# Cached-key logits of a hybrid decoder layer: queries stationary in 8-column blocks, keys streaming

## The chip, the cores and the metric

The kernel runs on one core of a Trainium2 chip. The metric is the device time of one execution in microseconds (us), smaller being better. TensorE (PE in the views) takes a matrix product in two records: a weight load (PEld), which puts the stationary operand into the array, and the product itself, which streams the moving operand through it. VectorE is DVE, ScalarE is ACT, GpSimd is POOL, and SP is the engine that issues nearly all transfers.

## The reference

One layer of a hybrid trunk is applied to a prompt of 1024 tokens and to 8 samples of 4 new tokens each (32 sample rows). The part that the change touches is the samples' attention over cached keys:

```python
for g in range(N_GROUPS):                       # 3 head groups of 4 heads, head width 128
    k_all = concatenate([buf[:, :, 0], kg])     # cached keys, then the new ones
    idx = n_buf + arange(t)[:, None] - dil * arange(win // dil + 1)[None, :]
    logits = einsum('bthd,btkhd->bthk', q, k_all[:, idx]) * ATT_SCALE + bias.T
    probs, lse = _softmax_lse(where(valid, logits, NEG_INF))
```

Because of the dilation (1, 4, 16), a sample row sees its own 128 cached keys: in group 0 the four rows of a sample share one block of 128 keys (8 blocks), in group 1 each row has its own (32 blocks), in group 2 two rows share one (16 blocks).

## The kernel before

After a prologue (norm, tables), the attention runs as 12 steps, one for each head j and group g, group fastest: step s has g = s % 3. PE works on two things at once, in an order written out by hand in the function `body` of `tensor`: `project(nxt, i)` makes one third of a q, k or v product of the next step (24 products of 352 columns, fp32r, line 1191), for i = 0 to 8, and between these stands the attention work of the current step: the transposes of v (lines 1212, 1214), the logits of the prompt (`logits`, 1229), the transposes of the probabilities (`transpose_probs`, 1261, 1256) and the products with v (`values`, 1270). After the 12 steps come the output products, the recurrent branch and a multi-layer perceptron, which the change does not touch.

`cached_logits(s, pc)` is the piece in question. For pc = 0 to 3, at i = 2 to 5, it takes a quarter of the step's key blocks, which lie in `kcache` with the head width on the partitions. For each block it loads the 128 keys as stationary operand and streams the 1, 2 or 4 query columns that need them, into columns of `pLT` (keys on the partitions, 32 sample rows as columns). A plain fp32 product is carried out in two passes, each with a weight load and a product, so a block leaves two of each in the trace: 16 loads for a piece in group 1, 8 in group 2, 4 in group 0. At i = 5 ACT copies `pLT` to `lt_s` (line 884). At i = 6 the last `logits` call multiplies the samples' queries with their new keys (line 1224) and transposes `lt_s` into rows (line 1225); DVE then takes the bias and the maximum.

On the other engines: ACT makes w_hi (line 795) and POOL w_lo (line 783) of each weight block; DVE makes maxima, scales the probabilities (line 993), which PE's transposes wait for, and in group 1 of heads 1 to 3 it also weighs and adds the head before (`weigh`, `combine`, lines 1094 to 1108), at i = 3 and 4.

Of the kernel before, what the change touches and what calls it, by code (L numbers as in the profile page):

```python
# [29 lines left out]
P = 128  # L30
D = 1024
KD = D // P
NP_ = 1024
DB, DS = 8, 4
NS = DB * DS
# [168 lines left out]
def prologue(nc, ctx, a, shared):  # L204
# [40 lines left out]
    def sync(sp):  # L245
        def load_w(b):
            sp.dma_start(w_raw[:, b], a["w_qkv"][b]).then_inc(S[f"w{b}_loaded"], 16)

        def store_pe(m):
            sp.wait_ge(S["pev"], m + 1)  # L250
            sp.dma_start(pe_dram[m], stage[:, m % 2]).then_inc(S[f"pe{m % 2}_stored"], 16)

        def expand(g):

            for h in range(HG):
                row = bias_dram[g, h]
# [12 lines left out]
        load_w(0)  # L269
        load_w(1)  # L270
        sp.dma_start(shared["gqk"][:], a["g_qk"]).then_inc(S["once"], 16)
        sp.dma_start(shared["same_seq"][:], a["same_seq"]).then_inc(S["once"], 16)
        for g in range(NG):
            sp.wait_ge(S["bias_copied"], 2 * (g + 1))
            sp.dma_start(bias_dram[g], brow[:, g, :]).then_inc(S["bias_stored"], 16)
        store_pe(0)
        store_pe(1)
        sp.wait_ge(x_loaded[KD - 1], 16)
        sp.wait_ge(S["bias_stored"], 16 * NG)
        for g in range(NG):  # L280
            expand(g)
            store_pe(2 * g + 2)
            store_pe(2 * g + 3)
# [181 lines left out]
def attention(nc, ctx, a, shared):  # L465
# [32 lines left out]
    lt_s = alloc("lt_s", [P, NS])  # L498
    L = alloc("L", [P, 2, 2, 2 * P])
    pt = alloc("pt", [P, 4, P])  # L500
    vals = alloc("vals", [P, NS])
# [19 lines left out]
    att_raw = nc.alloc_sbuf_tensor_at("att_raw", [P, HG, T], F32, offset=lo_at)  # L521
    att_lo = nc.alloc_sbuf_tensor_at("att_lo", [P, HG, T], F32R, offset=lo_at)
    shared.update(att_hi=att_hi, att_lo=att_lo, lo_at=lo_at, hi_at=hi_at, o_at=o_at, e_at=e_at, gqk=gqk, same_seq=same_seq,
                  m_all=m_all, s_all=s_all, L=L)
    assert hi_at - lo_at >= 4 * HG * T

    S = shared["S"]
    for n in ("w0_loaded w1_loaded whi wlo bias_loaded kc0_loaded kc1_loaded vc_loaded k_stored v_stored lse_stored e_loaded "
              "att_stored att_loaded att_hi att_lo once init2 initp proj sq_done ssum ln_done rs_done normed ones_done sq_hi_done sq_lo_done v_out vt_psum vt_done ga_out "
              "s_psum newb max_done nmax_done exp_done rcp_done p_norm pt_psum pt_ready o_psum o_ready new_used lt_ready "  # L530
              "kc_used lns lse_done lse_psum lse_copied mix_loaded mix_max sub ex mix_sum rec mixed mix_stored prod comb_a "
              "comb").split():
        S[n] = sem("at_" + n)

    earlier = {"probs_stored": ("once", 32), "probs_loaded": ("wp_lo", PKD), "vals_prod": ("p_hi", PKD), "vals_sum": ("wp_hi", PKD),
               "vals_done": ("sq_x", KD)}
    S.update({n: S[old] for n, (old, count) in earlier.items()})

# [84 lines left out]
    pLT, pSS, pLSE = pX[:, 0:NS], pX[0:NS, P:2 * P + NS], pX[0:NG * SLOTS, 384:512]  # L623

    def sync(sp):
        def load_w(b):
# [151 lines left out]
    def gpsimd(pool):  # L778

        def split_lo(b):  # L780
            pool.wait_ge(S["whi"], b + 1)
            nk = KD if b < NQ else HG
            pool.tensor_tensor(w_lo[:, b % 2, 0:nk], w_raw[:, b % 2, 0:nk], w_hi[:, b % 2, 0:nk].bitcast(F32), ALU.subtract).then_inc(S["wlo"], 1)  # L783

        def body(cur, nxt, i):
            if i % 3 == 0:
                split_lo(3 * nxt + i // 3 + 1)
        walk(body)

    def scalar(act):  # L790
# [67 lines left out]
        def body(cur, nxt, i):  # L858
# [16 lines left out]
            if cur is not None:  # L875
                j, g = divmod(cur, NG)
                if cur == NSTEP and i in (4, 5, 6):
                    split_head(i - 4)
                if core and 0 <= i - 2 < PAIRS:
                    exps(cur, i - 2)  # L880
                if core and i == 5:
                    act.wait_ge(S["kc_used"], 4 * (cur + 1))
                    wait(act, "s_psum", PAIRS * cur)
                    act.activation(lt_s[0:CK[g]], pLT[0:CK[g]], ACT.Copy).then_inc(S["lt_ready"], 1)
                if g == 0 and j and i == 0:
                    log_sums(j - 1)
                if g == 0 and j and i == 6:
                    weights(j - 1)
# [27 lines left out]
    def vector(dve):  # L916
# [240 lines left out]
                        combine(j - 1, 1)  # L1157

        dve.wait_ge(S["initp"], 3)
        wait(dve, "once", 16 * 2)  # L1160
# [7 lines left out]
    def tensor(pe):  # L1168
# [48 lines left out]
        def logits(s, p):  # L1217
# [4 lines left out]
            if p == PAIRS - 1:  # L1222
                pe.wait_ge(S["lt_ready"], s + 1)
                pe.matmul(pSS[:, 0:NS], q[:, NP_:T], k[:, NP_:T], start=True, stop=True)
                ins = pe.transpose(pSS[:, NS:NS + CK[g]], lt_s[0:CK[g], :], ident[0:CK[g], 0:CK[g]])
            else:
                for x, u in enumerate(pair_units(p)):
                    first, nb = keys(g, u)
                    ins = pe.matmul(pS[:, x * 256:x * 256 + nb * P], q[:, u * P:(u + 1) * P],  # L1229
                                    k[:, first * P:(first + nb) * P], start=True, stop=True)  # L1230
            ins.then_inc(S["s_psum"], 1)

        def cached_logits(s, pc):
# [7 lines left out]
            n = CSLOT[g] // 4  # L1241
            w = 8 // n
            for c in range(n):
                at = 8 * pc + c * w
                ins = pe.matmul(pLT[0:CK[g], at:at + w], kc[:, pc % 2, c, 0:CK[g]], qkt[s % 2][:, 0, NP_ + at:NP_ + at + w],  # L1245
                                start=True, stop=True)
            ins.then_inc(S["kc_used"], 1)

        def transpose_probs(s, p):
# [1363 lines left out]
def layout(i):  # L2613
# [5 lines left out]
    out["rel_bias"], out["bias_sel"] = i["rel_bias"], bias_selection()  # L2619
    of = np.arange(NS) // DS  # L2620
    out["same_seq"] = np.where(of[:, None] == of[None, :], 0, NEG).astype(np.float32)
    w_in = i["w_in"][0]
    att = 3 * NG * HG * HD
    qkv = w_in[:, :att].reshape(KD, P, 3, NG, HG, HD)
# [52 lines left out]
```

## Time and profile before

| what | value |
|---|---|
| time, median of 3 runs | 2085.67 us (2081.07 to 2087.2) |
| span of the profiled execution | 2086.8 us |
| PE busy | 2035.7 us (98%) |
| weight loads busy | 2001.3 us (96%) |
| DVE, ACT, POOL busy | 1178.7, 883.0, 778.5 us |
| loads of cached keys (line 1245) | 448 |

The profiled execution has its span as its only time in the views; it lies 1.1 us above the median of the runs and between the lowest and the highest. A record of a product starts when it is handed to the array and ends when its result is written, so that records overlap: what counts for pace is the distance from start to start, or from end to end.

### The profile page before, as it was taken

The numbers are of one execution on the slowest core, as the hardware profiler recorded it, in microseconds if no ns is written. First come the engines' busy times: TensorE is split into PE (matmuls) and PEld (weight loads), VectorE is DVE, ScalarE is ACT, GpSimd is POOL, SyncE is SP. The second block draws the span as 40 slices with busy tenths as digits, with TensorE's granted clock in tenths as the row PEclk, the third lists the DMA queues.
The fourth block names the chain that finished last, engine by engine and source line by source line (L and its number), as shares of the span: only waits on it lengthen the run. The fifth ranks groups of instructions, "written<-read, shape, count | busy, mean of one in ns | idle before, by whom it ended". The sixth has DMA issues, their size and how long they took to land.

```text
span 2086.8 us, 35359 instructions
## 1 busy us (share of the span) xinstructions
PE 2035.7 (98%) x14064; PEld 2001.3 (96%) x14064; DVE 1178.7 (56%) x1811; ACT 883.0 (42%) x1581; POOL 778.5 (37%) x594
## 2 busy tenths in 40 slices
PE   8999999999999999999999999999999899999998
PEld 6999999999999999999999999999999899999998
DVE  7433555555664532777712434767676667776654
ACT  6444444444433332666711234434344544444531
POOL 0111111111111122222222134555555799999830
PEclk9999999999999999999999999999999999999999
DMA  8124334344344422111111133243444654444132
GB/s 289 54 83 158 124 117 175 129 117 178 105 147 156 110 65 69 46 40 45 41 52 51 52 124 114 103 155 141 143 152 164 219 166 155 155 145 145 59 137 83
DMA packets 99670, 248.44 MB, mean 119 GB/s; under 512 B 22683, under 2 KB 35335, under 8 KB 97427
## 3 DMA queue, kind: packets, MB, share of 16 engines
q1 hardware_dynamic: 99508, 246.20, 35.7%
q8 instruction: 112, 1.84, 0.4%
q14 instruction: 50, 0.41, 0.1%
HBM read 193.65 MB, written 54.87 MB: 119 GB/s over the span
## 4 chain that ended last, share of the span: by engine, by line
PE 82%; POOL 5%; DVE 4%; issue 3%; ACT 3%; DMA 2%; SPq 0%; ACTq 0%; POOLq 0%; DVEq 0%
PE ps L1778 27%; PE ps L1832 25%; PE ps L1191 22%; POOL dn_lo L2226 3%; PE ps L1270 1%; PE ps L1245 1%; PE ps L1229 1%; DMA dn_raw<-w_ds 1%; PE ps L1261 1%; PE ps L1859 1%; PE ps L1202 1%; PE ps L1212 1%; PE ps L1203 0%; PE ps L1849 0%; POOL w_lo L2208 0%
## 5 line engine op out<-in xcount | busy, mean ns | idle before, releaser
L1191 PE MATMUL ps<-act_lo,w_hi 128*128 128x352 f32 x1056 | 352.3, 334 | 1.3 <-ACT pe_stage L312 1.3
L1191 PE MATMUL ps<-act_hi,w_lo 128*128 128x352 f32 x1056 | 341.5, 323 | 0.0
L1191 PE MATMUL ps<-act_hi,w_hi 128*128 128x352 f32 x1056 | 340.8, 323 | 0.0
L783 POOL TENSOR_TENSOR w_lo<-w_raw,w_hi 128x1024 fp32r<-128x1024 f32 (+1 forms) x44 | 107.2, 2437 | 608.3 <-ACT w_hi L795 608.3
L2208 POOL TENSOR_TENSOR w_lo<-w_raw,w_hi 128x1024 fp32r<-128x1024 f32 (+1 forms) x54 | 133.3, 2469 | 377.2 <-ACT w_hi L1894 377.2
L1191 PEld LDWEIGHTS ps<-act_lo,w_hi 128*128 128x128 f32 x1056 | 200.0, 189 | 2.6 <-ACT pe_stage L312 1.6
L1191 PEld LDWEIGHTS ps<-act_hi,w_hi 128*128 128x128 f32 x1056 | 200.5, 190 | 0.1
L1191 PEld LDWEIGHTS ps<-act_hi,w_lo 128*128 128x128 f32 x1056 | 199.6, 189 | 0.0
L1832 PE MATMUL ps<-op_lo,dn_hi 128*128 128x264 f32 x896 | 185.0, 288 | 14.8 <-POOL dn_lo L2226 8.1
L1832 PE MATMUL ps<-op_lo,up_hi 128*128 128x264 f32 x896 | 183.6, 286 | 4.9 <-issue 3.9
L2379 DVE TENSOR_TENSOR x_res<-x_res,ps 128x528 f32<-128x528 f32 x208 | 141.6, 699 | 75.9 <-PE ps L1832 74.7
L1832 PE MATMUL ps<-op_hi,dn_lo 128*128 128x264 f32 x896 | 183.0, 286 | 0.0
L1832 PE MATMUL ps<-op_hi,dn_hi 128*128 128x264 f32 x896 | 182.6, 285 | 0.0
L1832 PE MATMUL ps<-op_hi,up_lo 128*128 128x264 f32 x896 | 182.3, 285 | 0.0
L1832 PE MATMUL ps<-op_hi,up_hi 128*128 128x264 f32 x896 | 182.2, 285 | 0.0
L1778 PE MATMUL ps<-act_lo,w_hi 128*128 128x352 f32 x768 | 167.1, 326 | 3.5 <-POOL w_lo L2208 3.5
L1778 PE MATMUL ps<-act_hi,w_lo 128*128 128x352 f32 x768 | 166.0, 323 | 0.0
L1778 PE MATMUL ps<-act_hi,w_hi 128*128 128x352 f32 x768 | 165.7, 324 | 0.0
L2226 POOL TENSOR_TENSOR up_lo<-up_raw,up_hi 128x512 fp32r<-128x512 f32 x80 | 124.3, 1555 | 103.0 <-ACT up_hi L2014 103.0
L2226 POOL TENSOR_TENSOR dn_lo<-dn_raw,dn_hi 128x256 fp32r<-128x256 f32 x160 | 157.3, 1004 | 13.9 <-ACT dn_hi L2014 13.1
L1832 PEld LDWEIGHTS ps<-op_lo,dn_hi 128*128 128x128 f32 x896 | 139.8, 190 | 18.1 <-POOL dn_lo L2226 10.6
L1832 PEld LDWEIGHTS ps<-op_lo,up_hi 128*128 128x128 f32 x896 | 139.6, 190 | 5.4 <-issue 5.3
(319 smaller groups left out, 4404.3 us busy)
## 6 DMA issues: line engine op xcount, KB each, us to landing
hid_raw<-hid_dram SPq DMA_DIRECT2D x56, 528.0 KB, 4.0
w_raw<-w_qkv SPq DMA_DIRECT2D x36, 512.0 KB, 4.9
hid_dram<-hid_stage SPq DMA_DIRECT2D x16, 1056.0 KB, 5.0
probs_bc<-probs_dram SPq DMA_DIRECT2D x8, 2048.0 KB, 9.7
up_raw<-w_us SPq DMA_DIRECT2D x32, 512.0 KB, 6.5
dn_raw<-w_ds SPq DMA_DIRECT2D x64, 256.0 KB, 4.0
hid_dram<-hid_stage SPq DMA_DIRECT2D x16, 792.0 KB, 3.5
kcache<-kc SPq DMA_DIRECT2D x16, 512.0 KB, 4.2
```

The source lines that it names most:

```text
L783: pool.tensor_tensor(w_lo[:, b % 2, 0:nk], w_raw[:, b % 2, 0:nk], w_hi[:, b % 2, 0:nk].bitcast(F32), ALU.subtract).then_inc(S["wlo"], 1)
L1191: ins = pe.matmul(pj[c][:, 0:CH], w[:, b % 2, k], x[:, k, c * CH:(c + 1) * CH], start=k == 0 and x is act_lo, stop=k == KD - 1 and w is w_lo)
L1202: pe.matmul(pN[:, 0:CH], ones_r[:], sq_lo[:, n % 2], start=True, stop=False)
L1212: ins = pe.transpose(pPT[:, x * P:(x + 1) * P], vT[:, u * P:(u + 1) * P], ident[:])
L1229: ins = pe.matmul(pS[:, x * 256:x * 256 + nb * P], q[:, u * P:(u + 1) * P], k[:, first * P:(first + nb) * P], start=True, stop=True)
L1245: ins = pe.matmul(pLT[0:CK[g], at:at + w], kc[:, pc % 2, c, 0:CK[g]], qkt[s % 2][:, 0, NP_ + at:NP_ + at + w], start=True, stop=True)
L1261: ins = pe.transpose(pPT[:, at * P:(at + 1) * P], L[:, p % 2, x, b * P:(b + 1) * P], ident[:])
L1778: ins = pe.matmul(ps[s][:, c, 0:CH], w[:, k], at, start=k == 0 and x is lo, stop=k == nk - 1 and w is wlo)
L1832: ins = pe.matmul(out[:, q], w[:, k], x[:, at + k, q * QT:(q + 1) * QT], start=m in (1, 2, 7) and k == 0 and x is ol[o], stop=k == nk - 1 ...
L2208: pool.tensor_tensor(wlo[:, 0:nk], w_raw[:, s, 0:nk], whi[:, 0:nk].bitcast(F32), ALU.subtract).then_inc(S["wlo"], 1)
L2226: pool.tensor_tensor(lo, src, hi.bitcast(F32), ALU.subtract).then_inc(S["wlo_p"], 1)
L2379: dve.tensor_tensor(dst, dst, chain(r, m), ALU.add).then_inc(S[f"e{m}"], 1)
```

## The change

The roles are swapped. The queries of a block stand still, the 128 cached keys stream. POOL writes the queries of a step into a tile `q_spread` of zeros so that each block has 8 columns of its own: the block's 1, 2 or 4 queries at their place, zeros elsewhere. The block's product then goes to 8 partitions of `pLT`, at partition 0, 32, 64 or 96 by turns (four column parts of the array, each 32 columns wide); blocks that share a part add up, since the zeros leave the other rows alone. ACT copies four strips of 8 partitions instead of one of 32 columns, and a product with a 0/1 matrix `fold`, which a new transfer loads once, gathers the strips into 32 rows where the transpose stood.

```diff
+        sp.dma_start(shared["fold"][:], a["fold"]).then_inc(S["once"], 16)
...
+    def rounds(g):
+        return CSLOT[g] // 4
+
+    def spread_at(g, slot):
+        t, j = divmod(slot, 4)
+        at = QW * (rounds(g) * j + t)
+        return qd[:, at:at + QW]
...
+        def spread_queries(s):
+            g = s % NG
+            w, n = per_slot(g), rounds(g)
+            wait(pool, "kc_used", 4 * s)
+            pool.memset(qd[:], 0.0).then_inc(S["spread"], 1)
+            pool.wait_ge(S["spread"], 2 * s + 1)
+            pool.wait_ge(S["normed"], 6 * (s + 1))
+            q = qkt[s % 2][:, 0, NP_:T].rearrange("p (t j x) -> p t j x", t=n, j=4)
+            pool.tensor_copy(spread_places(g), q).then_inc(S["spread"], 1)
...
-                    act.activation(lt_s[0:CK[g]], pLT[0:CK[g]], ACT.Copy).then_inc(S["lt_ready"], 1)
+                    act.wait_ge(S["lt_zero"], 1)
+                    for c in range(4):
+                        own = slice(32 * c, 32 * c + QW)
+                        ins = act.activation(lt_s[own], pLT[own], ACT.Copy)
+                    ins.then_inc(S["lt_ready"], 1)
...
-                ins = pe.transpose(pSS[:, NS:NS + CK[g]], lt_s[0:CK[g], :], ident[0:CK[g], 0:CK[g]])
+                ins = pe.matmul(pSS[:, NS:NS + P], fold[:, g], lt_s[:], start=True, stop=True)
...
+                pe.wait_ge(S["spread"], 2 * (s + 1))
...
             for c in range(n):
-                at = 8 * pc + c * w
-                ins = pe.matmul(pLT[0:CK[g], at:at + w], kc[:, pc % 2, c, 0:CK[g]], qkt[s % 2][:, 0, NP_ + at:NP_ + at + w],
-                                start=True, stop=True)
+                t, col = divmod(n * pc + c, 4)
+                ins = pe.matmul(pLT[32 * col:32 * col + QW], spread_at(g, n * pc + c), kc[:, pc % 2, c], start=t == 0,
+                                stop=t == n - 1, skip_group_check=True)
```

PE's own list keeps its length and its order. Here is the second piece (i = 3) of step 1, a step of group 1, on PE before; the figures are output partitions by moving columns:

```order
L1191 MATMUL ps<-act_hi,w_lo 128x352
L1245 MATMUL ps<-qkt_72,kcache 128x1 [waits at_kc1_loaded]
L1245 MATMUL ps<-qkt_72,kcache 128x1 x7
L1229 MATMUL ps<-qkt_72 128x128 [waits at_max_done]
L1229 MATMUL ps<-qkt_72 128x256
```

And the same place on PE with the change:

```order
L1231 MATMUL ps<-act_hi,w_lo 128x352
L1285 MATMUL ps<-kcache,q_spread 8x128 [waits at_kc1_loaded]
L1285 MATMUL ps<-kcache,q_spread 8x128 x7
L1269 MATMUL ps<-qkt_72 128x128 [waits at_max_done]
L1269 MATMUL ps<-qkt_72 128x256
```

Eight products of one moving column onto 128 partitions have become eight of 128 moving columns onto 8 partitions, between the same neighbours, which both use the whole array.

The last logits of that step (i = 6) on PE, before:

```order
L1191 MATMUL ps<-act_hi,w_lo 128x352
L1224 MATMUL ps<-qkt_72 32x32 [waits at_lt_ready,at_max_done]
L1225 MATMUL ps<-ident,lt_s 32x128
L1261 MATMUL ps<-ident,L 128x128 [waits at_vt_done,at_pt_ready,at_p_norm]
L1261 MATMUL ps<-ident,L 128x128 x2
```

And with the change:

```order
L1231 MATMUL ps<-act_hi,w_lo 128x352
L1264 MATMUL ps<-qkt_72 32x32 [waits at_lt_ready,at_max_done]
L1265 MATMUL ps<-lt_s,fold 32x128
L1301 MATMUL ps<-ident,L 128x128 [waits at_vt_done,at_pt_ready,at_p_norm]
L1301 MATMUL ps<-ident,L 128x128 x2
```

The transpose has become a product of fold (32 columns) with lt_s, at the same place.

On POOL the new work of each step stands between the splits of two weight blocks (w_lo), here with the change, from the start of step 0:

```order
L805 TENSOR_TENSOR w_lo<-w_raw,w_hi 128x1024 [waits at_whi] x4
L812 MEMSET q_spread 128x256
L816 COPY q_spread<-qkt_71 128x2x4x4 [waits at_normed,at_spread]
L805 TENSOR_TENSOR w_lo<-w_raw,w_hi 128x1024 [waits at_whi] x3
L812 MEMSET q_spread 128x256 [waits at_kc_used]
L816 COPY q_spread<-qkt_72 128x8x4 [waits at_normed,at_spread]
```

Before, the splits of w_lo followed one another with nothing between them; now two instructions come after the first split of each step.

## Rows read from the trace of the kernel before

**Rows 1.** The page, part 1: busy us, share of the span, instructions.

```profile
PE 2035.7 (98%) x14064; PEld 2001.3 (96%) x14064; DVE 1178.7 (56%) x1811; ACT 883.0 (42%) x1581; POOL 778.5 (37%) x594
```

**Rows 2.** Busy time by stretch of the attention: engines, granted clock, DMA share, GB/s.

```profile
62.00:154.00 92.00, 92.00 (x605) 90.66 (x604) 34.88 (x105) 39.45 (x86) 14.36 (x6) 1.00 0.21 64
154.00:157.50 3.50, 3.50 (x13) 3.50 (x13) 1.85 (x9) 2.70 (x9) 0.00 (x0) 0.51 0.74 242
...
457.80:461.30 3.50, 3.50 (x14) 3.50 (x13) 1.75 (x8) 2.89 (x9) 0.00 (x0) 0.51 0.76 289
```

**Rows 3.** Instructions on tile kcache: count, duration min/median/max in ns, forms.

```profile
L1245 PEld LDWEIGHTS ps<-qkt,kcache x448: 187/192/192, 100.9 to 677.4; 128*128 128x128 f32 x150
L1245 PE MATMUL ps<-qkt,kcache x448: 166/250/253, 101.0 to 677.4; 128*128 128x1 f32 x85, 128*128 128x2 f32 x43, 128*128 128x4 f32 x22
```

**Rows 4.** Timeline of weight loads, a piece of group 1: start us, us, merged.

```profile
303.22 1.86 PEld L1245 LDWEIGHTS ps<-qkt,kcache 128*128 128x128 f32 x16
305.00 0.30 PEld L1229 LDWEIGHTS ps<-qkt 128*128 128x128 f32 x2
```

**Rows 5.** Groups of PE instructions from 75 to 720 us: busy us, mean ns.

```profile
L1261 PE MATMUL ps<-ident,L 128*128 128x128 f32 x140 | 23.3, 274 | 1.4 <-DVE L L993 1.2
```

**Rows 6.** Timeline of products at the last logits of step 1.

```profile
181.47 0.32 PE L1191 MATMUL ps<-act_hi,w_hi 128*128 128x352 f32 x1
181.63 0.32 PE L1191 MATMUL ps<-act_hi,w_lo 128*128 128x352 f32 x1
181.88 0.25 PE L1224 MATMUL ps<-qkt 128*32 128x32 f32 x2
182.06 0.28 PE L1225 MATMUL ps<-ident,lt_s 128*32 128x128 f32 x1
182.18 0.49 PE L1261 MATMUL ps<-ident,L 128*128 128x128 f32 x3
```

**Rows 7.** Timeline of the weight loads there; in brackets the idle time before.

```profile
181.88 0.14 PEld L1224 LDWEIGHTS ps<-qkt 128*32 128x32 f32 x2 [0.22 <-issue]
```

**Rows 8.** Timeline of products at the samples' product with v, step 2.

```profile
238.91 0.40 PE L1281 MATMUL ps<-pt,v_tok 32*128 32x32 f32 x2
239.25 0.43 PE L1191 MATMUL ps<-act_lo,w_hi 128*128 128x352 f32 x1
239.51 0.32 PE L1191 MATMUL ps<-act_hi,w_hi 128*128 128x352 f32 x1
```

**Rows 9.** Timeline of all engines at i = 4 of step 4 (group 1).

```profile
319.37 0.55 DVE L993 TENSOR_SCALAR L<-L,rsum 128x128 f32<-128x128 f32 x2
...
319.98 0.31 PEld L1261 LDWEIGHTS ps<-ident,L 128*128 128x128 f32 x3 [0.45 <-DVE L L993]
```

**Rows 10.** Timeline of DVE at i = 5 of that step.

```profile
326.65 0.55 DVE L993 TENSOR_SCALAR L<-L,rsum 128x128 f32<-128x128 f32 x2
```

**Rows 11.** Timeline of PE there.

```profile
327.90 0.49 PE L1261 MATMUL ps<-ident,L 128*128 128x128 f32 x3
```

**Rows 12.** Timeline of ACT at i = 5 of step 1.

```profile
178.62 0.17 ACT L884 ACTIVATE lt_s<-ps 128x32 f32<-128x32 f32 x1
```

**Rows 13.** Timeline of POOL in step 3 (current group 0).

```profile
240.51 2.39 POOL L783 TENSOR_TENSOR w_lo<-w_raw,w_hi 128x1024 fp32r<-128x1024 f32 x1 [8.95 <-ACT w_hi L795]
259.53 2.37 POOL L783 TENSOR_TENSOR w_lo<-w_raw,w_hi 128x1024 fp32r<-128x1024 f32 x1 [16.64 <-ACT w_hi L795]
```

**Rows 14.** Timeline of PE, first piece of step 3.

```profile
253.29 0.51 PE L1245 MATMUL ps<-qkt,kcache 128*128 128x4 f32 x4
```

**Rows 15.** Groups of POOL instructions: busy us, mean ns.

```profile
L2214 POOL COPY tmp<-tmp 128x1056 f32<-128x1056 f32 x1 | 1.1, 1070 | 8.5 <-ACT tmp L1991 8.5
...
L289 POOL MEMSET ones<- 128x128 f32 x1 | 0.2, 204 | 0.1
```

**Rows 16.** Timeline of PE where the granted clock fell.

```profile
154.35 0.49 PE L1191 MATMUL ps<-act_hi,w_lo 128*128 128x352 f32 x1
154.65 0.49 PE L1191 MATMUL ps<-act_lo,w_hi 128*128 128x352 f32 x1
```

More of the change, by code:

```diff
@@ L497, in attention @@
     same_seq = alloc("same_seq", [NS, NS])
-    lt_s = alloc("lt_s", [P, NS])
+    qd = alloc("q_spread", [P, 256])
+    fold = alloc("fold", [P, NG, NS])
+    lt_s = alloc("lt_s", [P, P])
     L = alloc("L", [P, 2, 2, 2 * P])
@@ L523, in attention @@
     shared.update(att_hi=att_hi, att_lo=att_lo, lo_at=lo_at, hi_at=hi_at, o_at=o_at, e_at=e_at, gqk=gqk, same_seq=same_seq,
-                  m_all=m_all, s_all=s_all, L=L)
+                  m_all=m_all, s_all=s_all, L=L, fold=fold)
     assert hi_at - lo_at >= 4 * HG * T
@@ L530, in attention @@
               "s_psum newb max_done nmax_done exp_done rcp_done p_norm pt_psum pt_ready o_psum o_ready new_used lt_ready "
-              "kc_used lns lse_done lse_psum lse_copied mix_loaded mix_max sub ex mix_sum rec mixed mix_stored prod comb_a "
+              "kc_used spread lt_zero lns lse_done lse_psum lse_copied mix_loaded mix_max sub ex mix_sum rec mixed mix_stored prod comb_a "
               "comb").split():
         S[n] = sem("at_" + n)
-    earlier = {"probs_stored": ("once", 32), "probs_loaded": ("wp_lo", PKD), "vals_prod": ("p_hi", PKD), "vals_sum": ("wp_hi", PKD),
+    earlier = {"probs_stored": ("once", 48), "probs_loaded": ("wp_lo", PKD), "vals_prod": ("p_hi", PKD), "vals_sum": ("wp_hi", PKD),
                "vals_done": ("sq_x", KD)}
@@ L622, in attention, with per_slot, spread_places @@
     pO, pX = (shared["pair"][:, c] for c in range(2))
-    pLT, pSS, pLSE = pX[:, 0:NS], pX[0:NS, P:2 * P + NS], pX[0:NG * SLOTS, 384:512]
+    pLT, pSS, pLSE = pX[:, 0:P], pX[0:NS, P:2 * P + NS], pX[0:NG * SLOTS, 384:512]
+    QW = 8
+    def per_slot(g):
+        return NS // CSLOT[g]
+    def rounds(g):
[4 more added lines that the diff above has]
+        return qd[:, at:at + QW]
+    def spread_places(g):
+        w, n = per_slot(g), rounds(g)
+        at = qd[:]
+        return bass.AP(at.tensor, at.offset, [[256, P], [QW + w, n], [QW * n, 4], [1, w]])
     def sync(sp):
@@ L783, in split_lo @@
             pool.tensor_tensor(w_lo[:, b % 2, 0:nk], w_raw[:, b % 2, 0:nk], w_hi[:, b % 2, 0:nk].bitcast(F32), ALU.subtract).then_inc(S["wlo"], 1)
+        def spread_queries(s):
+            g = s % NG
+            w, n = per_slot(g), rounds(g)
+            wait(pool, "kc_used", 4 * s)
[4 more added lines that the diff above has]
+            pool.tensor_copy(spread_places(g), q).then_inc(S["spread"], 1)
         def body(cur, nxt, i):
@@ L787, in body @@
                 split_lo(3 * nxt + i // 3 + 1)
+            if i == 0 and cur is not None and cur < NSTEP:
+                spread_queries(cur)
+        pool.memset(lt_s[:], 0.0).then_inc(S["lt_zero"], 1)
         walk(body)
@@ L1159, in vector @@
         dve.wait_ge(S["initp"], 3)
-        wait(dve, "once", 16 * 2)
+        wait(dve, "once", 16 * 3)
         dve.tensor_scalar(gqk[:, 0:1], gqk[:, 0:1], SCALE, None, ALU.mult).then_inc(S["init2"], 1)
@@ L1240, in cached_logits @@
                 wait(pe, "lse_copied", j)
[L1241 to L1242 removed]
+                pe.wait_ge(S["spread"], 2 * (s + 1))
+            n = rounds(g)
             for c in range(n):
[L1244 to L1246 removed]
+                t, col = divmod(n * pc + c, 4)
+                ins = pe.matmul(pLT[32 * col:32 * col + QW], spread_at(g, n * pc + c), kc[:, pc % 2, c], start=t == 0,
+                                stop=t == n - 1, skip_group_check=True)
             ins.then_inc(S["kc_used"], 1)
@@ L2621, in layout @@
     out["same_seq"] = np.where(of[:, None] == of[None, :], 0, NEG).astype(np.float32)
+    fold = np.zeros((P, NG, NS), np.float32)
+    for g in range(NG):
+        w = NS // CSLOT[g]
+        for s in range(NS):
+            t, col = divmod(s // w, 4)
+            fold[32 * col + w * t + s % w, g, s] = 1.0
+    out["fold"] = fold
     w_in = i["w_in"][0]
```

## The prediction

> **What bounds the kernel now.** I read the page's busy shares first: PE is busy for 2035.7 of 2086.8 us, and no other engine for more than 56% [rows 1]. Then the attention by stretches, since the change lies there alone: from 62 to 154 us PE is busy for 92.00 of 92.00 us, DVE for 35, ACT for 39, POOL for 14 [rows 2]. So in these steps every nanosecond that PE's list grows or shrinks by goes to the end, unless another engine is then late. Last I asked for the tile of the cached keys: 448 loads of 128 columns and 448 products of 1, 2 or 4 columns, from 100.9 to 677.4 us, with no wait named [rows 3].
>
> **What the old pieces cost.** In a piece of group 1, 16 loads take 1.86 us together and one lasts 0.19, so they start (1.86 - 0.19) / 15 = 0.111 us apart; the next load, at 305.00, follows at the same pace [rows 3, 4]. The 4 columns or fewer stream inside that time. So the piece costs loads times 0.111: 0.44 us in group 0 (4 loads), 1.78 in group 1 (16), 0.89 in group 2 (8). There are 16 pieces of each group: 49.8 us in all.
>
> **What a streaming pass costs.** The new pass streams 128 fp32 columns. The nearest row is the transpose of 128 fp32 columns: three of them take 0.49 us, one 0.274, so they stand (0.49 - 0.274) / 2 = 0.108 us apart [rows 5, 6]; I take 0.109. A pass alone is therefore as dear as the load that it replaces. All gain must come from products that run beside each other on different column parts, and no row of this trace shows two products streaming at once.
>
> **What a piece costs at its ends.** The trace does show the array being cut: line 1224 uses 32 of its columns, line 1281 32 of its rows. Going in: products of 352 columns start 0.16 us apart, so the next would have started at 181.79; instead line 1224's load starts at 181.88, after 0.22 us in which the load side waited for nothing that is shown [rows 6, 7]. From end to end it is the same: the product before ends at 181.95, the two passes of 32 columns at 182.13, where two streams of 0.027 (a quarter of 0.109 each) would have taken until 182.01. Entry costs 0.12 us. Coming out: line 1281 ends at 239.31, the next product of 352 columns at 239.68, 0.36 later instead of 0.16 [rows 8]: its load could not run ahead. Exit costs 0.20 us. A piece stands between whole-array work on both sides, also at i = 2, because line 1214's transpose shows no such gap, nor does 1225's towards 1261 [rows 6]; so each of the 48 pieces pays 0.32 us, 15.4 us in all.
>
> **How far passes overlap.** Each block leaves two passes, one behind the other on the same column part. The second must wait until the first has streamed; the first pass of the next block, on another part, can start with it. If products start in program order, a block thus costs one pass instead of two, and the piece one pass more at its end. The page "TensorE: Matmul & The Clock Gate" of the Trainium skill (Part 3, The mechanism) states that products keep program order in start and end; no run here shows it for column parts.
>
> A rule that speaks against the change stands in the same place of that page: a weight load overlaps a product in flight only when the row groups differ, and all column parts here share theirs. The row shows otherwise for line 1224: the two loads of 32 columns take 0.14 us together and 0.108 each, so the second starts 0.03 after the first, while the first product still streams [rows 7]. By the row the loads are hidden; by the rule each would add its time, which would put the sum up by the 5.8 us below at least.
>
> **The sum with pairs overlapping** (per piece, with 0.32 for the ends):
> - group 0, 2 blocks: 3 x 0.109 + 0.32 = 0.65 for 0.44, +0.20; 16 pieces +3.2 us
> - group 1, 8 blocks: 9 x 0.109 + 0.32 = 1.30 for 1.78, -0.48; 16 pieces -7.6 us
> - group 2, 4 blocks: 5 x 0.109 + 0.32 = 0.87 for 0.89, -0.02; 16 pieces -0.4 us
> - the gather: before, from 1224's end (182.13) to the first transpose of 1261 (182.18 + 0.27 = 182.45) 0.32 us; now two passes, the exit and that transpose, 0.22 + 0.20 + 0.11 = 0.53; 12 times +0.2, +2.4 us
> - DVE gives a part back. In group 1 of heads 1 to 3 its weighing of the head before lies between the maxima of i = 3 and the scaled probabilities of i = 4, and PE already waits for these at 319.98 (load side idle for 0.45) [rows 9]. What the piece of i = 4 saves there becomes waiting: 3 x 0.45, +1.3 us. One slot later the probabilities are ready at 327.20, PE comes at 327.90 [rows 10, 11], so 0.7 us of cover is left and that gain stays.
> - a load of 8 columns between blocks: hidden it costs nothing; wholly exposed at line 1224's 0.026 per block it costs 224 x 0.026 = 5.8 us. As 8 columns are a quarter of 32 I take a quarter, +1.5 us.
>
> Sum: 3.2 - 7.6 - 0.4 + 2.4 + 1.3 + 1.5 = +0.4 us, with bounds -1.1 and +4.7 from the last term.
>
> **Edits costed at nothing.** POOL's zeroing (256 columns; 0.20 us for 128) and copy (at most the 1.07 of 1056 columns) take 1.5 us at most [rows 15]; they stand after the split of 240.51, over at 242.90, and PE's first piece comes at 253.29 [rows 13, 14]: 10.4 us of cover, and the next split is at 259.53. ACT's four strips instead of one copy (0.17 us) add 0.5 to 1.0 us; the copy is done at 178.79, line 1224 needs it at 181.88 [rows 6, 12], so 3.1 us of cover; without it, 12 x 1.0 = 12 us. `fold` (48 KB, once) at that stretch's 64 GB/s is 0.75 us [rows 2], in the prologue, and first needed after the first piece at 100.9 [rows 3].
>
> So the profiled execution would go from 2086.8 to 2087.2. The median of the runs lies 1.1 us lower; from it I forecast 2086.1, which is no change: 0.3% (6.3 us) is about what a measurement of this kernel can tell.
>
> **The rivals.**
>
> *No overlap, slower.* If the column parts stream one after the other (one reading path for the moving keys is enough for that), a pass costs 0.109 each: group 0 0.44 + 0.32 for 0.44, +0.31; group 1 1.74 + 0.32 for 1.78, +0.29; group 2 0.87 + 0.32 for 0.89, +0.30; 48 x 0.30 = 14.4, with the gather +16.8 us: 2102.5. With loads exposed too, 448 x 0.026 = 11.6 more: 2114. For it: no row shows overlap. Against it: the loads in line 1224 do run beside a product. It decides once fewer than about half of the blocks overlap (each that does not costs 0.109; 6.3 us is 58 of 224).
>
> *Four at a time, faster.* If a waiting second pass does not hold up the next block, a part carries n/2 passes: group 0 0.22 + 0.32 (+0.10), group 1 0.44 + 0.32 (-1.02), group 2 0.22 + 0.32 (-0.35); 16 x -1.27 = -20.4, gather +2.4, DVE now gives back about 1.35 x 3 = 4.0: -14.0 us, 2071.7. For it: four parts. Against it: it needs a product to overtake an earlier one in the list. The page "TensorEngine Tiling (Array Packing)" (When to Use Tiling) gives 4x for such a swap of stationary and streaming operands with 32 columns, and no run here shows it.
>
> *The clock.* In two stretches of the attention the granted clock was 0.51 (the lower level, 1.2 of 2.4 GHz) [rows 2]; both lie just after a piece of group 1, with little streaming. A product then took 0.30 instead of 0.16 us [rows 16], for 12 products: 1.6 us each time. If the new pieces cause none, -3.1 us; products on 8 of 128 columns may cause more, and from five more on (+8 us, 2094) the change is slower.
>
> **How the numbers follow.** Pairs overlapping 0.50 (own range 2082 to 2091: the terms' bounds and the two clock falls), no overlap 0.30, four at a time 0.12, clock 0.08. I forecast the likeliest, 2086.1. The range leaves out the fourfold case (0.12) and the no-overlap case with most loads exposed (some 0.08): 2078 to 2106. Faster 0.19 (fourfold, and a little of the first case without clock falls), same 0.46 (the first case less its ends), slower 0.35 (no overlap, most of the clock's, the first case with loads exposed).
>
> **What would show it.** In the changed profile: products onto 8 partitions whose ends stand some 0.11 us apart per block (0.22 without overlap, 0.06 fourfold); a gap of about 0.09 us at the load side before each piece and 0.2 us more than before at the first logits product after it; pieces of 0.65, 1.30 and 0.87 us; a longer wait for DVE line 993 in steps 4, 7 and 10; no PE wait for POOL's queries or ACT's strips. The prediction is wrong if ends or loads cost otherwise than lines 1224 and 1281 show, or if parts overlap more or less than in pairs.

## The result, and the profile after

| what | before | after |
|---|---|---|
| time, median of 4 runs of each | 2085.3 us (2081.07 to 2087.2) | 2073.81 us (2072.24 to 2077.74) |
| ratio to before | | 0.9947, interval 0.9932 to 0.9962 |
| span of the profiled execution | 2086.8 us | 2073.3 us |

The change makes the kernel 11.5 us (0.5%) faster. The forecast was no change (2086.1 us, 2078 to 2106); the measured time lies below its range. The rival "four at a time" (2071.7) was the right one. In the lines of the changed kernel the attention stands 40 further down: line 1285 is the cached piece (1245 before), 1231 the projection (1191), 1269 the logits (1229), 1264 and 1265 the last logits and the gather (1224, 1225), 1301 and 1296 the transposes of the probabilities (1261, 1256), 1033 DVE's scaling of them (993).

The page of the kernel after, part 1, answers to [rows 1]; PE lost 21 us of busy time, the span only 13.5:

```profile
PE 2014.8 (97%) x14076; PEld 1955.7 (94%) x14076; DVE 1188.1 (57%) x1811; ACT 893.8 (43%) x1617; POOL 783.1 (38%) x619
```

The timeline of the kernel after, a piece of group 1 and the load behind it (start us, us, merged; in brackets the idle time before):

```profile
302.39 0.34 PEld L1285 LDWEIGHTS ps<-kcache,q_spread 128*8 128x8 f32 x16 [0.22 <-issue]
302.39 0.62 PE L1285 MATMUL ps<-kcache,q_spread 128*8 128x128 f32 x16
...
302.95 0.52 PEld L1269 LDWEIGHTS ps<-qkt 128*128 128x128 f32 x4 [0.22 <-issue]
```

Sixteen products of 128 columns take 0.62 us together, where one lasts 0.273 (the rows of the tile, next). Four on each column part, 0.109 apart, make 0.273 + 3 x 0.109 = 0.60; in pairs, with nine passes, it would have been 0.273 + 8 x 0.109 = 1.15. The sixteen loads of 8 columns take 0.34 us in all and lie inside. Before, the same sixteen loads took 1.86 [rows 4]. The profile models the ends of products and doesn't observe them, but the starts of the four rounds stand as far apart (302.395, 302.507, 302.616, 302.725), and the times of the runs below bear the distances out.

The tile kcache in the kernel after (duration min/median/max in ns), which answers to [rows 3]:

```profile
L1285 PEld LDWEIGHTS ps<-kcache,q_spread x448: 85/88/90, 98.7 to 663.8; 128*8 128x8 f32 x150
L1285 PE MATMUL ps<-kcache,q_spread x448: 272/273/277, 98.7 to 663.9; 128*8 128x128 f32 x150
```

**Where the rest went.** PE's records, put in the order of their ends, give each product a distance to the end before it. Summed by line from the start of step 0 to the last product of line 1191 (1231), they account for the whole of 662.9 us before and 650.8 after:

| part | after minus before, us |
|---|---|
| 48 pieces, with the product behind each | -21.2 |
| new waits for DVE's probabilities at the transposes (1261 and 1256; now 1301 and 1296) | +10.5 |
| a wait of that kind in the last step before, gone | -1.4 |
| gather (1225 and the first transpose behind it) | +1.9 |
| projection and its helpers (clock falls gone, a few more short waits) | -1.9 |

They sum to -12.1, which is the whole; the other 1.4 of the 13.5 lie outside the attention. So half of what the pieces saved came back as waits for DVE. The waits by engine and line from 60 to 720 us (waited for, us in total, times, longest us), first of the kernel before:

```profile
PEld ps L1261 <- DVE L L993: 2.8, 4, 1.4
...
PE ps L1261 <- DVE L L993: 1.2, 1, 1.2
PEld ps L1256 <- DVE L L993: 1.1, 3, 0.4
```

and of the kernel after:

```profile
PEld ps L1285 <- issue: 10.9, 48, 0.3
PEld ps L1269 <- issue: 10.5, 48, 0.2
PEld ps L1301 <- DVE L L1033: 7.9, 6, 2.0
PEld ps L1296 <- DVE L L1033: 6.1, 7, 1.3
PE ps L1301 <- DVE L L1033: 5.5, 6, 1.6
PE ps L1296 <- DVE L L1033: 4.1, 6, 1.0
```

The first two lines are the ends of the 48 pieces, none of which existed before. The other four are the waits for DVE: 9.6 us of idle PE, where there was little but one of 1.2 (in the last step, and gone now). The idle time is less than the 10.5 above, because records overlap and the start of each wait lies under the last product's. The stretches of the kernel after show both them and the clock (columns as in [rows 2]):

```profile
49.50:170.50 121.00, 119.93 (x822) 114.42 (x822) 54.80 (x164) 57.28 (x131) 20.09 (x12) 1.00 0.28 94
170.50:322.00 151.50, 147.38 (x1026) 137.23 (x1025) 89.02 (x233) 69.98 (x181) 22.96 (x15) 1.00 0.42 138
```

In the second stretch, about three steps long, PE is idle for 4.1 us. The granted clock is 1.00 in both: the fall at 154 us [rows 16] is not there.

### The profile page after: what moved, and what is told of

It is laid out like the page before. It is cut to its first block, busy times and chain, and to the rows that moved or that the text cites. A ratio compares the mean times of both kernels' runs of the same rounds, so it can differ in the third digit from the quotient of the medians.

```text
span 2073.3 us, 35460 instructions
## 1 busy us (share of the span) xinstructions
PE 2014.8 (97%) x14076; PEld 1955.7 (94%) x14076; DVE 1188.1 (57%) x1811; ACT 893.8 (43%) x1617; POOL 783.1 (38%) x619
## 4 chain that ended last, share of the span: by engine, by line
PE 80%; DVE 6%; POOL 6%; ACT 3%; issue 2%; DMA 2%; SPq 0%; ACTq 0%; DVEq 0%; POOLq 0%
PE ps L1818 26%; PE ps L1872 25%; PE ps L1231 21%; POOL dn_lo L2266 3%; PE ps L1269 1%; PE ps L1310 1%; DVE probs_bc L1090 1%; DMA dn_raw<-w_ds 1%; PE ps L1301 1%; PE ps L1285 1%; POOL w_lo L2248 1%; DVE o L1136 1%; DVE o L1147 1%; POOL dn_raw L2284 1%; PE ps L1899 1%
```

## The experiments

Each was run beside the kernel before on the same chip; its median was 2084.26 us for the first four and 2084.71 us for the others. The kernel after stood 11.5 us under before in its own runs, and differences are held against that. The intervals of these ratios reach some 3 us to either side, so a step between two versions is known from totals to about 4 us; what is smaller is read from the records.

### How many passes overlap

**e1, one column part.** All blocks go to partition 0, so that no two passes can run side by side; ACT copies its four strips from there.

```diff
-                ins = pe.matmul(pLT[32 * col:32 * col + QW], ..., start=t == 0, stop=t == n - 1, ...)
+                at = 32 * (col % 1)
+                ins = pe.matmul(pLT[at:at + QW], ..., start=True, stop=True, ...)
```

> The changed kernel with every block's product on the first column part (partitions 0 to 7) alone; each product starts afresh, so the cached logits are those of a few blocks only and the samples' outputs are not the reference's; the count and size of the instructions stay. If different column parts are what lets products run beside each other, all passes of a piece now stand 0.109 us apart: first to last end 1.64 us in group 1 (0.35 with four parts), 0.76 in group 2 (0.13), 0.33 in group 0 (0.12), together 16 x 2.13 = 34 us more, of which up to 8 come back as shorter waits for DVE: 2100 to 2108 us. Rival: the passes are short because only 8 columns of the array are used, whichever they are; then the time stays at 2074.

Measured: 2097.74 us in one run. The timeline of a piece of group 1 in e1:

```profile
312.66 1.91 PE L1287 MATMUL ps<-kcache,q_spread 128*8 128x128 f32 x16
```

That is 0.273 + 15 x 0.109 = 1.91: one pass after the other. A pass of 128 fp32 columns costs 0.109 us, as the transposes had shown [rows 5, 6]. The total is 2 us under the expected range. The twelve steps of the attention, from one step's first projection product to the next step's, took 619.66 us, 26.1 more than the kernel after (593.51): the 34 us of passes less 8 of waits that are gone, as PE, being later, hardly waits at line 1301's counterpart. What is missing from the total lies outside the attention.

**e2, two column parts.** The same with `col % 2`.

```diff
-                at = 32 * (col % 1)
+                at = 32 * (col % 2)
```

> The changed kernel with only the first two column parts, by turns (again the samples' outputs are not the reference's). If each part works off its own passes, a piece has half as many passes one behind the other as with one part: first to last end 0.77 us in group 1, 0.33 in group 2, 0.12 in group 0 as with four; 16 x 0.62 = 10 us above the changed kernel less up to 8 of shorter DVE waits: 2076 to 2084. Rival (pairs overlap because the second pass of a block holds up the next block, as forecast): 9 passes behind one another in group 1 whatever the number of parts, 0.87 us.

Measured: 2085.07 us in one run, 1 us above the expected range. The timeline of a piece of group 1 in e2:

```profile
307.87 1.05 PE L1287 MATMUL ps<-kcache,q_spread 128*8 128x128 f32 x16
```

Eight passes on each part make 0.273 + 7 x 0.109 = 1.04. So each part works through its own passes and what the others do doesn't matter. At the pieces two parts save 11 us of the 21 that four save, and PE's waits for DVE (6.3 us of idle time at the transposes) take back a good part. By its total this one run gains nothing over before, but its twelve steps are 5.7 us shorter (599.90 against 605.57), of which up to 3.2 may be the clock's (it fell twice in the attention before, and not in e2's). So whether two parts would pay is open, and three were not run.

**e3, blocks of one part in a row.** In group 1 the eight blocks go in part order 0, 0, 1, 1, 2, 2, 3, 3 instead of 0, 1, 2, 3, 0, 1, 2, 3. If a pass that waits for its part held up those behind it in the list, this order would be the dear one.

```diff
-            for c in range(n):
+            for c in (0, 4, 1, 5, 2, 6, 3, 7) if n == 8 else range(n):
```

> The changed kernel with the 8 blocks of a group-1 piece issued part by part (parts 0,0,1,1,2,2,3,3 instead of 0,1,2,3,0,1,2,3); nothing is left out. First to last end of such a piece: 0.35 us as before if a waiting pass holds up nothing at all; 0.98 if a part holds one running and one waiting pass and the list stops at the next one for that part; 1.31 if products start strictly in the order of the list. In time: 2074; 2074 + 16 x 0.63 less what DVE waits give back = 2077 to 2084; 2080 to 2089.

Measured: 2077.82 us in one run, and the timeline of a piece of group 1 in e3:

```profile
304.83 0.64 PE L1285 MATMUL ps<-kcache,q_spread 128*8 128x128 f32 x16
```

0.64 us instead of 0.62. In both orders a pass that waits for its part holds up none behind it on another part. This is the run that fells the step on which the forecast stood. The total alone would have fitted the second case (2077 to 2084), since it lies 4 us above the median after. But the twelve steps have the same length in both profiled executions (593.96 and 593.51 us), so the order isn't what makes that difference.

### What the ends of a piece cost

**e8, pieces in pairs.** After's kernel with two pieces at i = 3 and two at i = 5: 24 entries and exits instead of 48, with the same products.

```diff
-                if core and 0 <= i - 2 < 4:
+                if core and i in (3, 5):
+                    cached_logits(cur, i - 3)
                     cached_logits(cur, i - 2)
```

> The changed kernel with its four pieces of a step put together in twos, at i = 3 and i = 5, so that the array is taken apart and put together 24 times instead of 48. If the ends of a piece cost the 0.30 us that the trace shows, 7.2 us go; in group 1 of heads 1 to 3 the piece of i = 4 no longer covers DVE's weighing, which gives back up to 0.55 us three times; 2067 to 2069. Rival: the ends cost nothing of their own (they only show time that the products would need anyway): 2073 to 2075.

Measured: 2066.04 us (2065.66 to 2067.09), ratio 0.9913 (0.9898 to 0.9928): 18.7 us under before, 7.2 more than the kernel after and 1 us under the expected range; the rival is out. That 24 ends at 0.30 us are just 7.2 is partly luck: the twelve steps are 8.5 us shorter than after's (584.97). In groups 1 and 2 each end that is saved gives 0.32 us (in group 1 twice 0.86 becomes 1.30, and 0.11 for the logits product that has lost its piece). In group 0 it gives 0.50, because a piece of two blocks fills only two of the four column parts and a pair fills all four: twice 0.71 becomes 0.75, and 0.16 for the logits product. The timeline of a pair of group 1 in e8:

```profile
300.13 1.06 PE L1285 MATMUL ps<-kcache,q_spread 128*8 128x128 f32 x32
```

Thirty-two products take 1.06, again 0.109 for each further four.

**e10, group 0 as before.** Only groups 1 and 2 get the new form; in group 0 keys stand still and 4 query columns stream, ACT makes its one copy, and a plain transpose follows.

```diff
-                    for c in range(4):
+                    if g == 0:
+                        ins = act.activation(lt_0[:], pLT[:, 0:NS], ACT.Copy)
+                    for c in range(4 if g else 0):
...
+            for c in range(n if g == 0 else 0):
+                at = 8 * pc + 4 * c
+                ins = pe.matmul(pLT[:, at:at + 4], kc[:, pc % 2, c], qkt[s % 2][:, 0, NP_ + at:NP_ + at + 4], ...)
...
-            for c in range(n):
+            for c in range(n if g else 0):
```

> The changed kernel with group 0 alone taken back to the old form (keys stationary, ACT's one copy, the transpose). By the trace a group-0 piece is 0.07 us dearer in the new form and the gather 0.2: steps 0, 3, 6, 9 get 0.5 us shorter each, less what DVE's wait of 0.37 takes in three of them: 2072 to 2073. Rival: the change gains in group 0 too, and these steps get longer.

Measured: 2071.66 us in one run. The steps of group 0, in the order 0, 3, 6, 9, go from 49.41 and three times 51.25 us back to 49.04 and three of 50.31 to 50.36, where they stood before the change (49.09 and 50.28 to 50.37). So in group 0 the new form loses: 3.1 us over four steps by the trace, and 1.6 by the one run of the total (13.1 under before instead of 11.5; just under the expected range). In three of the steps that is nearly twice the 0.5 expected. Of it the pieces are some 0.3 us per step and the gather 0.15; 0.55 is PE's wait for DVE in steps 3, 6 and 9, which is gone here, and which ACT's strips had brought about (below). Nor does it condemn the form: in pairs, as in e8, a step's four pieces of group 0 cost 1.83 us with the two logits products that then stand alone, where the old ones cost 2.55.

### Where the gain went

**e6, DVE's work moved.** After's kernel, with the weighing of the head before spread over i = 2 to 5 instead of 3 and 4, and the third and fourth quarter of the product of probabilities and cached values one slot later. The same work is done, away from the scaling of the probabilities that PE waits for.

```diff
-                if 0 < cur <= NSTEP and cur % NG != 1 and 4 <= i < 8:
-                    cached_values(cur - 1, i - 4)
+                at = (4, 5, 7, 8) if cur < NSTEP else (4, 5, 6, 7)
+                if 0 < cur <= NSTEP and cur % NG != 1 and i in at:
+                    cached_values(cur - 1, at.index(i))
...
-                    if i == 3:
+                    if i == 2:
                         weigh(j - 1, 0)
+                    elif i == 3:
                         weigh(j - 1, 1)
...
+                    elif i == 5:
                         combine(j - 1, 1)
```

> The changed kernel with two pieces of DVE work moved along the slots of a step and nothing else: the weighing of the head before from i = 3, 4 to i = 2 to 5, and the third and fourth quarter of the cached values from i = 6, 7 to i = 7, 8. If DVE's work ahead of the scaled probabilities is where the gain of the change is given back (PE waits of 1.56 and 0.28 us in steps 4, 7, 10, of 0.98 in steps 2, 5, 8 and of 0.37 in steps 3, 6, 9, together 9.6 us), 6 to 8 us come free: 2066 to 2068. Rival: the waits only move on to the next place where PE needs DVE, because DVE's work as a whole is what counts: 2072 to 2074.

Measured: 2066.73 us (2065.88 to 2067.9), ratio 0.9918 (0.9901 to 0.9934): 17.5 under before, 6.0 more than the kernel after. The waits of e6 from 60 to 720 us:

```profile
PE ps L1324 <- ACT pt L882: 2.3, 1, 2.3
PE ps L1304 <- DVE L L1033: 1.5, 3, 0.5
```

Of 9.6 us of waiting for the probabilities 1.5 are left, but one new wait of 2.3 us stands in the last step: there ACT's next copy waits until DVE has added the cached values, which I had moved later. The granted clock fell just behind that wait (0.51 from 670.5 to 674 us), and nowhere else in e6's attention. The versions below leave that step's slots alone.

**e7, the same moves on the kernel before.** This tells whether the moves are worth something by themselves.

> The kernel before with the same two moves of DVE work (in the last attention step the cached values keep their slots). If the moves only free what the change gave back, there is little here to free: PE waited 0.09 us in steps 2, 5, 8 and 0.06 in steps 4, 7, 10, together 0.5 us: 2083.5 to 2085. Rival: the moves are good by themselves, whatever the form of the products: 2077 to 2079.

Measured: 2083.44 us (10 runs, 2079.23 to 2085.63), ratio 0.999 (0.998 to 1.0): 1.3 us by the medians, anything from none to 4 by the interval, and the rival is out. By the profiled executions the moves gain some 2.4 us here, more than the 0.5 expected: the steps of group 2 go from 46.8 to 46.5 us, and those of group 1 in which the clock didn't fall from 54.15 to 53.67. PE's records show no gap there before, only its load side waits, and that costs time too. On the kernel after, the same moves shorten steps 0 to 10 by 11.3 us. So most of DVE's lateness came with the change; by which of its edits is worked out below.

**e12, moves and pairs.** The edits of e6 (with the last step's slots kept) and of e8 together.

> The changed kernel with both edits: the moved DVE work (in the last attention step the cached values keep their slots, for which PE waited 2.3 us in the run before) and the pieces in twos. If the two gains are separate: 2066.7 - 2.0 - 7.2 + up to 3 x 0.75 of longer DVE waits in group 1 = 2058 to 2060. Rival: DVE is what sets the pace of the steps by now, and the pieces in twos add nothing: 2064 to 2066.

Measured: 2057.54 us (2056.07 to 2058.71), ratio 0.9871 (0.9856 to 0.9886): 27.2 us under before, which beats both kernels and lies just under the expected range. Its wait for the probabilities from 60 to 720 us:

```profile
PE ps L1304 <- DVE L L1033: 3.5, 4, 1.4
```

The two gains add (6.0 and 7.2 beyond after's 11.5 make 24.7, and the last step's wait of 2.3 is avoided). Two of the four waits left, of 1.45 and 0.55 us in step 7, stand in no other step. The timeline of e12 there:

```profile
440.99 1.26 DVE L1134 TENSOR_TENSOR o<-o,e_bc 128x1056 f32<-128x1056 f32 x1 [3.04 <-DMA e_bc<-mix_dram]
...
441.92 2.53 POOL L805 TENSOR_TENSOR w_lo<-w_raw,w_hi 128x1024 fp32r<-128x1024 f32 x1 [15.60 <-ACT w_hi L831]
...
442.36 2.44 DVE L1033 TENSOR_SCALAR L<-L,rsum 128x128 f32<-128x128 f32 x2
```

The weighing now begins at i = 2 and there had to wait 3.04 us for the transfer of its factors. The scaling of the probabilities behind it then fell under POOL's split and took 2.44 us instead of 0.55. So DVE's list has room left for a better order.

## Why the prediction was wrong

**The step that failed** is "If products start in program order, a block thus costs one pass instead of two", with the choice of "pairs overlapping" for the sum. I gave four at a time 0.12, since "it needs a product to overtake an earlier one in the list". On the column parts they do: e1, e2 and e3 show 16, 8 and 4 passes of 0.109 on the longest part, in either order. The trace of before could not show it, since it has no two products on different parts. But of two pages of the Trainium skill I let the one's rule for the order of products decide against the other's figure of four. The page "TensorE: Matmul & The Clock Gate" of the Trainium skill (Part 3, The mechanism) has products keep program order in start and end; e3 differs from what that rule would give, and the measurement decides. The figure of 4x in the Trainium skill's page "TensorEngine Tiling (Array Packing)" (When to Use Tiling) holds here between the ends of a piece: sixteen times 0.109 in e1, four times after.

That was not all: two of the prices that I put on the engines beside PE failed too, DVE's share and ACT's strips (below).

**The pieces**, from the end of the product before to that of the product behind, 16 of each group, after minus before:

| group | forecast, pairs | rival, four at a time | measured |
|---|---|---|---|
| 0 | +0.20 us | +0.10 | +0.07 (0.64 to 0.71) |
| 1 | -0.48 | -1.02 | -1.04 (1.90 to 0.86) |
| 2 | -0.02 | -0.35 | -0.36 (1.00 to 0.64) |

With the right overlap the prices that I had read from rows hold to 0.03 us.

**The ends** were right. I read 0.12 for the entry and 0.20 for the exit from lines 1224 and 1281. In the records after, the first pass ends 0.206 after the product before, of which 0.109 is its own stream, and the product behind ends 0.306 after the last pass, of which 0.107 is its own: 0.10 and 0.20. e8 confirms the sum by taking half of them away: 0.32 us for each end saved in groups 1 and 2.

**The loads of 8 columns** were priced at +1.5 us and cost nothing that shows: sixteen take 0.34 us inside the 0.62 of their products. The rule that I had set against this, of the Trainium skill's page "TensorE: Matmul & The Clock Gate" (Part 3, The mechanism), has a load overlap a product only when the row groups differ. It is not borne out here.

**DVE's share** was the mis-sized term: +1.3 in my sum, +4.0 in the rival's, +10.5 measured. I looked at group 1 alone, and even there at one cause of two.

In group 1 of heads 1 to 3 it is 2.0 us a step, 6.0 in all. I had counted what the piece of i = 4 saves. But the pieces before it moved DVE's work as well, and under a POOL instruction. One slot later, where I had read 0.7 us of cover, PE waits for 0.28 us too. The timeline of the kernel after in step 4, which answers to [rows 9]:

```profile
302.85 2.37 POOL L805 TENSOR_TENSOR w_lo<-w_raw,w_hi 128x1024 fp32r<-128x1024 f32 x1 [16.35 <-ACT w_hi L831]
...
304.59 0.65 DVE L1068 TENSOR_SCALAR nmax<-m_all 128x2 f32<-128x2 f32 x1
...
310.72 0.55 DVE L1033 TENSOR_SCALAR L<-L,rsum 128x128 f32<-128x128 f32 x2
...
311.32 0.31 PEld L1301 LDWEIGHTS ps<-ident,L 128*128 128x128 f32 x3 [1.96 <-DVE L L1033]
311.32 0.44 PE L1301 MATMUL ps<-ident,L 128*128 128x128 f32 x2 [1.56 <-DVE L L1033]
```

DVE's operation on two columns takes 0.65 us, until POOL's is over (305.22), and everything behind it, the weighing included, comes later. With the 1.04 us that the piece of i = 4 saves this makes 1.04 + 0.48 = 1.52, and PE's wait is 1.56.

The other 4.5 us stand at line 1296, mostly late in the steps of group 2 (0.9 each) and of group 0 (0.55 in three of them), where I had not looked. There, too, a DVE instruction runs into one of POOL. The timeline of the kernel after late in step 2:

```profile
221.24 2.40 POOL L805 TENSOR_TENSOR w_lo<-w_raw,w_hi 128x1024 fp32r<-128x1024 f32 x1 [15.23 <-ACT w_hi L831]
...
221.65 3.07 DVE L1090 TENSOR_TENSOR probs_bc<-probs_bc,vcache 128x1024 f32<-128x1024 f32 x1
...
226.06 0.29 DVE L1033 TENSOR_SCALAR L<-L,rsum 32x160 f32<-32x160 f32 x1
...
226.41 0.28 PE L1296 MATMUL ps<-ident,L 128*32 128x128 f32 x1 [0.98 <-DVE L L1033]
```

At the same two places (late in step 2, and in step 4) the timeline of the kernel before has:

```profile
229.18 2.37 POOL L783 TENSOR_TENSOR w_lo<-w_raw,w_hi 128x1024 fp32r<-128x1024 f32 x1 [15.28 <-ACT w_hi L795]
230.47 2.17 DVE L1050 TENSOR_TENSOR probs_bc<-probs_bc,vcache 128x1024 f32<-128x1024 f32 x1
...
310.90 2.35 POOL L783 TENSOR_TENSOR w_lo<-w_raw,w_hi 128x1024 fp32r<-128x1024 f32 x1 [17.95 <-ACT w_hi L795]
313.72 0.17 DVE L1028 TENSOR_SCALAR nmax<-m_all 128x2 f32<-128x2 f32 x1
```

There the small operation missed POOL's, and the long one met its last part only.

Late in the steps it isn't PE's shorter pieces that moved the two against each other. In group 0 the pieces are longer than before, and in e1 those of group 2 are too (1.28 us instead of 1.00), yet there nearly the same waits stand (0.98 and 0.31 us, three times each). The waits of e1 from 60 to 720 us:

```profile
PE ps L1298 <- DVE L L1034: 3.9, 6, 1.0
```

DVE's product starts 0.42 us after POOL's instruction in e1's steps of group 2 and 1.06 in those of group 0, almost as in the kernel after. What moved it, as the traces show, is ACT's four strips, which e1 has as well. They stand in ACT's list ahead of the next w_hi, which POOL's split waits for, so POOL starts later, while DVE follows PE. Step 3, a step of group 0, in the timeline of the kernel before:

```profile
274.52 0.17 ACT L884 ACTIVATE lt_s<-ps 128x32 f32<-128x32 f32 x1
278.12 2.42 POOL L783 TENSOR_TENSOR w_lo<-w_raw,w_hi 128x1024 fp32r<-128x1024 f32 x1 [16.22 <-ACT w_hi L795]
280.07 1.56 DVE L1050 TENSOR_TENSOR probs_bc<-probs_bc,vcache 128x1024 f32<-128x1024 f32 x1
```

the same in the timeline of the kernel after:

```profile
266.86 1.09 ACT L923 ACTIVATE lt_s<-ps 8x128 f32<-8x128 f32 x4
271.52 2.39 POOL L805 TENSOR_TENSOR w_lo<-w_raw,w_hi 128x1024 fp32r<-128x1024 f32 x1 [17.43 <-ACT w_hi L831]
272.54 2.46 DVE L1090 TENSOR_TENSOR probs_bc<-probs_bc,vcache 128x1024 f32<-128x1024 f32 x1
```

and in that of e10, where ACT makes one copy in this group:

```profile
266.75 0.17 ACT L925 ACTIVATE lt<-ps 128x32 f32<-128x32 f32 x1
270.35 2.41 POOL L806 TENSOR_TENSOR w_lo<-w_raw,w_hi 128x1024 fp32r<-128x1024 f32 x1 [16.21 <-ACT w_hi L834]
272.30 1.55 DVE L1095 TENSOR_TENSOR probs_bc<-probs_bc,vcache 128x1024 f32<-128x1024 f32 x1
```

From the copy to POOL's start it is 3.60, 4.66 and 3.60 us; DVE's product starts 1.95, 1.02 and 1.95 us after POOL's instruction and takes 1.56, 2.46 and 1.55. Of the three, the kernel after alone has PE's wait of 0.37 us in steps 3, 6 and 9. So for group 0 e10 points to the strips, although it takes back the rest of the new form in that group too. For group 2, where DVE's product starts 0.41 instead of 1.29 us after POOL's, e1 rules out the pieces, and the strips are read from the traces, as are the 0.48 us in group 1. e6 shows, by moving DVE's work, that its lateness is what PE waits for.

**The gather** was priced at +0.2 us each and cost 0.155, 1.9 in all. The timeline of the kernel after at the last logits of step 1 answers to [rows 6]:

```profile
174.16 0.25 PE L1264 MATMUL ps<-qkt 128*32 128x32 f32 x2
174.24 0.38 PE L1265 MATMUL ps<-lt_s,fold 128*32 128x128 f32 x2
174.56 0.55 PE L1301 MATMUL ps<-ident,L 128*128 128x128 f32 x3
```

From 1264's end to the first end of 1301 it is 0.48 us in every step, where I had 0.53. Before, it was 0.32 in eleven of the steps, as I had worked out; in the last the transpose had to wait for DVE besides.

**The edits costed at nothing.** POOL's zeroing and copy cost nothing that shows; ACT's strips did cost. POOL's and ACT's groups from 60 to 720 us in the kernel after (busy us, mean ns; idle before):

```profile
L812 POOL MEMSET q_spread<- 128x256 f32 x12 | 3.8, 313 | 0.0
```

```profile
L923 ACT ACTIVATE lt_s<-ps 8x128 f32<-8x128 f32 x48 | 12.7, 265 | 0.4
```

Four strips take 4 x 0.265 = 1.06 us, 0.9 more than one copy [rows 12] and inside the bound that I gave, and no wait of PE names POOL's queries or the strips. But the 3.1 us of cover that I had read held for the product that needs them (line 1264) and not for what stands behind them in ACT's list. By way of w_hi, POOL's split and DVE's product they cost PE some 4.3 us by the traces: 3 x 0.55 in group 0 and 3 x 0.9 in group 2. That is the step that failed here: I took an engine's added work for free because the next user of its result had time.

**The clock stays open.** The profiled execution before had two falls in the attention [rows 2, 16], the one after none, and neither had e7's, which has the old pieces. So the new pieces are not needed for them to stay away. In the attention up to 3.2 of the 13.5 us between the two spans may be the clock's; the medians can't be split this way. The fear that the new pieces bring more falls was wrong: no profiled execution of the kernels run here with them shows more than one in the attention.

**The total.** "Four at a time" came out 2.1 us from the measured median, but not only by being right: its waits for DVE were 6.5 us too low, its gather 0.5 too high, its pieces saved 0.8 too little, and the profiled execution gained 4.7 us that it had not counted: 1.4 from the last step's wait, 1.9 at the projection (mainly the clock) and 1.4 outside the attention. That these make up for one another is luck. The spans lie 13.5 us apart, the medians 11.5.

## What to carry to other kernels

Where a small stationary operand would do, streams on four column parts run four at a time even if neighbours in the list share a part; stretches with fewer blocks than parts leave some of them empty (group 0 here). What is left to pay is the ends of each such stretch (0.30 us here), so put the stretches together before anything else. Where the bound engine has no idle time, a saving on it is worth only the cover that the engines it waits for still have: list every place where it or its load side waits for them, also those of 0.1 us, since each such place gives nothing beyond its cover. And when a saving shifts work against a third engine's fixed schedule, look for what now runs beside what. The same goes for work added to an engine that has time: ask what stands behind it in that engine's list, and who waits for that.

## What the runs showed of the hardware that I had not expected

The 0.109 us for one pass is paid per column part, and passes on another part are not held up by one that waits (0.62 and 0.64 us in either order). And some of DVE's operations hardly get on while POOL's split works. Not all: in step 3 after, a copy out of ps took its usual 0.42 us in the midst of one. But DVE's product of 1024 columns, 1.22 us by itself, took 3.07 when it began 0.41 us after the start of a POOL instruction of 2.40, so that it ended 1.08 us after that one; before the change it took 2.17, from 1.29 us after the start of one of 2.37, and ended 1.09 us after it. In all thirteen such meetings in the attention of the two kernels it ended 1.08 to 1.09 us after POOL's instruction, whether it began 0.41 or 1.95 us after that one's start. This fits a DVE product that makes nearly all of its way after POOL's end. The page "SBUF — State Buffer" of the Trainium skill (SBUF: two separate sides) says that DVE and GpSimd share a pair of ports as an exclusive lock, which a DVE operation with two inputs in SBUF needs too (against a GpSimd operation that reads SBUF, as this one does), and that the later of the two is blocked until the other is over. These rows agree to 0.14 us: a full 1.22 us after POOL's end would have given 3.21 and 2.30.
